# Two weight blocks queued in place of three in the second half of the weight stream, three buffers taken earlier, one instruction for the last sum

## The chip, the cores and the metric

One Trainium2 chip, eight cores, one launch. Each core computes 64 of the 512 output rows and reads all weights for itself. The metric is the device time of the slowest core in microseconds (us).

## The reference, cut to what matters

One layer of a hybrid decoder over 512 tokens behind 16 meta tokens, all in float32: a joint input projection feeds an attention group and a state-space group, both go through one output projection, and a gated MLP with a width-3 convolution follows.

```
for l in range(DEPTH):                       # DEPTH = 1, D_MODEL = 1024, D_FF = 2816
    hn = rms_norm(h, norm_mix_pre[l])
    q_c, kv_c, k_pe, z, xbc, dt_raw = split_cols(hn @ w_in[l], IN_SPLITS)
    attn = mla_group(q_c, kv_c, k_pe, ...)
    ssm = ssd_group(z, xbc, dt_raw, ...)
    mix = jnp.concatenate([rms_norm(attn, attn_out_norm[l]), ssm], axis=-1) @ w_out[l]
    h = h + rms_norm(mix, norm_mix_post[l])
    hn = rms_norm(h, norm_ffn_pre[l])
    h = h + rms_norm(conv_ffn(hn, w_up[l], ffn_conv_w[l], ffn_conv_b[l], w_down[l]), norm_ffn_post[l])
return h[:, N_META:]

def conv_ffn(h, w_up, conv_w, conv_b, w_down):
    u = causal_dwconv(h @ w_up, conv_w, conv_b)
    g, v = jnp.split(u, 2, axis=-1)
    return (jax.nn.silu(g) * v) @ w_down
```

## The kernel before, in words

All weights are cut into 118 blocks, nearly all of 128 x 1024 float32 (512 KB), listed in `STREAM` in the order in which TensorE multiplies them. SyncE (SP) issues one DMA for each block in that order, in `load` (line 396), and TensorE uses them in the same order; `AT[name]` is a block's place in the list. The last 66 blocks are those of the MLP: 44 up blocks (`up0` to `up43`) and 22 down blocks (`dn0` to `dn21`). They come in 11 chunks of four up blocks, and from the fourth chunk on two down blocks stand in each chunk; the last six down blocks, `dn16` to `dn21`, stand alone at the end.

Before it issues block i, SP waits for three things in turn. First, that block i-3 has landed (lines 399 and 400, `QUEUED = 3`), so that at most three blocks are in flight. Second, that the block which held the same buffer before has been multiplied (line 402, `s_used` counts multiplied blocks). Third, for some buffers that were other data before, a wait written into the order of SP (lines 443 to 464): the blocks behind `LATE` = `out5` are `late`, and `late[20:23]` stand behind `s_S` (the attention's last scores), `late[23:-12]` behind `s_ol` (the last latent values, after which the keys' memory is free). Two small DMAs, the last norm's gain, stand ahead of the last 12 blocks.

Which buffer a late block gets is the list `CYCLE` (line 123), which is gone through in turn from `out5` on. Its entries 20 to 23 are the four buffers `KEYS_AT` laid over the keys, so that `dn2` (late number 23) goes to the keys' fourth buffer, and `up18`, `up19` and `dn3` to the buffers that held `uv0`, `out8` and `out9`, which the ring frees as TensorE multiplies them.

TensorE multiplies an up block in 16 matmuls of 128 x 64 by 66 columns and a down block in 4 matmuls by 256 columns; the profile records each float32 matmul as two. At the end of the order of TensorE the down blocks `dn20` and `dn21` are multiplied in two halves of the output each (lines 1643 to 1648), ScalarE squares each half, TensorE sums the squares over the pairs of partitions, ScalarE makes the factor of the norm from it, and VectorE multiplies the output by it and adds the residual, 64 partitions at a time (lines 1189 to 1192). SP writes one half of the output to memory behind the first of these two instructions and ScalarE's queue the other half behind the second (lines 465 and 799).

Of the kernel before, what the change touches and what calls it, by code (L numbers as in the profile page):

```python
# [9 lines left out]
ALU = mybir.AluOpType  # L10
# [9 lines left out]
OWN = SEQ // CORES  # L20
# [51 lines left out]
STREAM = (  # L72
    [("kd", KD * 80, True), ("kv0", D, True), ("kv1", D, True), ("B0", D, True)]
    + [(f"q{i}", 2 * R_Q, False) for i in range(2)] + [("B1", D, True)]
    + [(f"q{i}", 2 * R_Q, False) for i in range(2, 4)]
    + [("C0", D, False), ("C1", D, False), ("uq0", 2 * BANK, False), ("xs0", D, True)]
    + [(f"uq{i}", min(2, 9 - 2 * i) * BANK, False) for i in range(1, 5)]
    + [("uk0", 4 * R_KV, False), ("xs1", D, True), ("uk1", 4 * R_KV, False), ("xs2", D, True)]
    + [b for m in range(3, 5) for b in ((f"z{2 * m - 6}", D, False), (f"xs{m}", D, True), (f"z{2 * m - 5}", D, False))]
    + [(f"xs{m}", D, True) for m in range(5, XT)]  # L80
# [10 lines left out]
AT = {name: i for i, (name, _, _) in enumerate(STREAM)}  # L91
# [7 lines left out]
RING_AT, NORM_AT, QUERY_AT, PART_AT, LENT_AT, WEIGHED_AT, STATE_AT, KEYS_AT, X_AT = (  # L99
    0, RING, RING + 1, RING + 2, RING + 2 + PARTS, RING + 4 + PARTS, RING + 5 + PARTS, RING + 9 + PARTS,  # L100
    RING + 13 + PARTS)
TURN = RING + 2
LATE = AT["out5"]
QUEUED = 3
X_CUTS = ((0, 1), (1, 2), (2, 4), (4, 6), (6, 8))
UP_BANKS = (0, 1, 2, 3)
PIECES = ((0, 256), (256, 512))
# [6 lines left out]
def in_turn(name):  # L114
    r = AT[name] - sum(AT[lent] < AT[name] for lent in LENT)
    return r if r < RING else (r - RING) % TURN


def part_of(name):
# [5 lines left out]
    + [X_AT + x for x in range(8)]  # L125
    + [in_turn("z6"), in_turn("z7"), WEIGHED_AT]
    + [STATE_AT + x for x in range(4)]
    + [KEYS_AT + x for x in range(4)]
    + [(in_turn("z7") + 1 + x) % TURN for x in range(TURN - 4)]
)  # L130
assert len(set(CYCLE)) == len(CYCLE)

# [1 line left out]
def home_at(i):  # L134
    name = STREAM[i][0]
    if name in LENT:
        return LENT_AT + LENT.index(name)
    return in_turn(name) if i < LATE else CYCLE[(i - LATE) % len(CYCLE)]


def held(home, i):
    return [b for b in range(i) if home_at(b) == home]


def layer(nc, x_t, x_win, weights, vectors, skip, gains, cos, sin, rope_win, score_mask, y_t):
    with ExitStack() as ctx:
        def sem(name):
            return ctx.enter_context(nc.semaphore(name))
# [9 lines left out]
        def fixed(name, shape, dt=F32):  # L158
            t = nc.alloc_sbuf_tensor_at(name, shape, dt, offset=top[0])
            top[0] += size(shape, dt)  # L160
            return t
# [6 lines left out]
        def at(name, shape, area, off, dt=F32):  # L168
            assert area[0] + off + size(shape, dt) <= area[1], name
            return nc.alloc_sbuf_tensor_at(name, shape, dt, offset=area[0] + off)  # L170
# [20 lines left out]
        stat = fixed("stat", [P, 32])  # L191
# [59 lines left out]
        y_out = at("y_out", [P, D // 2], A_E1, 4 * TB + 5248)  # L251
# [45 lines left out]
        ps = ctx.enter_context(nc.psum_tensor("ps", [P, 8, BANK], F32))  # L297

        s_x = [sem(f"x_landed_{i}") for i in range(len(X_CUTS))]
        s_land = [sem(f"block_landed_{i}") for i in range(QUEUED + 1)]  # L300
        s_vec, s_tab, s_gain, s_out = (
# [39 lines left out]
        s_h1t, s_down, s_ysq2, s_ylast, s_rlast, s_yo = (  # L341
            sem(n) for n in ("h1_turned", "down_piece_done", "y_piece_squared", "y_squares_summed", "rstd_last",
                             "y_out_ready"))

        def landed(name):
            i = AT[name]
            return s_land[i % (QUEUED + 1)], 16 * (i // (QUEUED + 1) + 1)

        def used(name):
            return s_used, AT[name] + 1  # L350
# [34 lines left out]
        ST_NM, ST_DEN, ST_RDEN, ST_LAST, ST_EPS = 0, 6, 12, 18, 24  # L385
        eps = stat[:, ST_EPS:ST_EPS + 1]

        def col(c, n=P):
            return stat[0:n, c:c + 1]
# [4 lines left out]
        @block.sync  # L394
        def _(sp):
            def load(name):
                i = AT[name]
                h = home_at(i)
                if i >= QUEUED:
                    sp.wait_ge(*landed(STREAM[i - QUEUED][0]))  # L400
                if held(h, i):
                    sp.wait_ge(s_used, held(h, i)[-1] + 1)
                elif h == RING - 1:
                    sp.wait_ge(s_sqadd, 3)
                elif h == NORM_AT:
                    sp.wait_ge(s_kvt, KKV)
                    sp.wait_ge(s_mask, 1)
                elif h == QUERY_AT:
                    sp.wait_ge(*used("uq4"))
                elif h == LENT_AT:  # L410
                    sp.wait_ge(s_cb, 1)
                elif h == LENT_AT + 1:
                    sp.wait_ge(*used("uk1"))
                sp.dma_start(home[h][:, 0:STREAM[i][1]], weights[name]).then_inc(s_land[i % (QUEUED + 1)], 16)

            def load_x(c):
                a, b = X_CUTS[c]
                sp.dma_start(x32[:, a:b, :], x_t[:, a:b, :]).then_inc(s_x[c], 16)

            def load_table(out, table):  # L420
                sp.dma_start(out, table).then_inc(s_tab, 16)

            load("kd")
            load_x(0)
            sp.dma_start(vec[:, :], vectors).then_inc(s_vec, 16)
            load("kv0")
            load_x(1)
            load_x(2)
            load("kv1")
            load_x(3)  # L430
            load_x(4)
            load("B0")
            load_table(mask32[:, :], score_mask)
            load_table(rot_1[0:ROPE, :], cos)
            load_table(rot_1[ROPE:P, :], sin)
            load_table(rot_2[0:ROPE, :], sin)
            load_table(rot_2[ROPE:P, :], cos)
            load_table(skip_b[:, :], skip.broadcast_to([WIN, SH]))
            load_table(gain_rows[:, :], gains[0:1, :].rearrange("a (k p) -> (a k) p", p=P))
            for name, _, _ in STREAM[AT["B0"] + 1:LATE]:  # L440
                load(name)

            late = [name for name, _, _ in STREAM[LATE:]]
            sp.wait_ge(*used("xs5"))
            load(late[0])
            for name in late[1:15]:
                load(name)
            sp.wait_ge(s_st, XT)
            load(late[15])
            sp.wait_ge(s_y, 1)  # L450
            for name in late[16:20]:
                load(name)
            sp.wait_ge(s_S, RT)
            for name in late[20:23]:
                load(name)
            sp.wait_ge(s_ol, RT)
            for name in late[23:-12]:
                load(name)
            sp.wait_ge(s_x2, 4)
            for h in range(2):  # L460
                sp.dma_start(gain_l[h * OWN:(h + 1) * OWN, :],
                             gains[1:2, h * BANK:(h + 1) * BANK].broadcast_to([OWN, BANK])).then_inc(s_gain, 16)
            for name in late[-12:]:
                load(name)
            sp.wait_ge(s_yo, 1)
            sp.dma_start(y_t[:, 0:BANK], y_out[0:OWN, :]).then_inc(s_out, 16)
            sp.wait_ge(s_out, 32)

        @block.gpsimd
        def _(pool):  # L470
# [44 lines left out]

            for c in range(len(X_CUTS)):
                pool.wait_ge(s_x[c], 16)
# [11 lines left out]
        def _(act):  # L529
# [266 lines left out]
            step(sc.activation(col(ST_LAST + 4), ps[:, 5, 0:1], ACT.Ln, scale=1.0 / D, bias=eps))  # L796
            done()
            sc.activation(col(ST_LAST + 4), col(ST_LAST + 4), ACT.Exp, scale=-0.5).then_inc(s_rlast, 1)
            act.wait_ge(s_yo, 2)
            act.dma_start(y_t[:, BANK:], y_out[OWN:P, :]).then_inc(s_out, 16)  # L800

        @block.vector
        def _(dve):
            ve = nc.vector
# [6 lines left out]
            def done():  # L811
                dve.wait_ge(s_dve, n[0])
# [373 lines left out]
            dve.wait_ge(s_rlast, 1)  # L1186
            dve.wait_ge(s_h1t, 1)
            done()
            for h in range(2):
                rows_h = slice(h * OWN, (h + 1) * OWN)  # L1190
                ve.scalar_tensor_tensor(y_out[rows_h, :], y_out[rows_h, :], stat[rows_h, ST_LAST + 4:ST_LAST + 5],
                                        ps[rows_h, 4, :], ALU.mult, ALU.add).then_inc(s_yo, 1)

        @block.tensor
        def _(pe):
# [564 lines left out]
```

## Time and profile before

| | us |
|---|---|
| median of 3 runs | 279.8 (279.07 to 280.43) |
| the profiled execution, whole | 280.58 |
| its span on core 2, the slowest | 278.8 |
| spans of the eight cores | 273.0 to 278.8 |
| TensorE busy on core 2 | 254.2 (91%) |
| VectorE, ScalarE busy | 146.4, 91.0 |
| moved by DMA | 64.99 MB, mean 233 GB/s |

All times below are those of core 2 where no other core is named, and count from the start of its span. From 0 to about 190 us the projections, the attention and the state-space part run, with the output projection at their end, and from 198 to 273 us the MLP. The span ends with the write of the output.

### The profile page before, as it was taken

The page shows a single profiled execution, that of the slowest core. Times are in us where ns is not written, and L with a number is a line of the kernel's source. Part 1 is how long each engine was busy: PE and PEld are TensorE (multiplying, and loading weights), DVE is VectorE, ACT ScalarE, POOL GpSimd, SP SyncE. Part 2 cuts the span into 40 slices and gives each one's busy share as a digit, 9 for nine tenths or more (in the row PEclk, how much of TensorE's full clock was granted, in tenths as well). Part 3 has the DMA queues.
Part 4 walks back from the last instruction along what each step waited for, and adds up shares of the span by engine and source line. Part 5 has one row for each costly group of instructions (what it writes and reads, how often), then busy time and mean ns, then how long its engine had stood idle before and what let it go on. Part 6 is the DMA issues. An engine that isn't in the chain of part 4 may idle for free.

```text
span 278.8 us, 9189 instructions; the slowest of 8 cores (273.0 to 278.8 us)
## 1 busy us (share of the span) xinstructions
PE 254.2 (91%) x4107; PEld 235.2 (84%) x4107; DVE 146.4 (52%) x302; ACT 91.0 (33%) x193; POOL 11.4 (4%) x33
## 2 busy tenths in 40 slices
PE   8699999899998899999999999997978988899892
PEld 8699988899988899999778667997877878888781
DVE  2587479981577885875553420211604555444333
ACT  3560451351544233222232342101105433222242
POOL 8131000000000000100000000000000000000000
PEclk9989999999999999999999999999979999999997
DMA  6999986887059997233998852688977889989701
GB/s 166 290 239 261 278 289 211 264 307 257 0 151 311 291 327 246 79 135 127 296 328 282 305 200 105 213 267 275 312 226 280 264 292 290 296 289 288 246 4 38
DMA packets 18705, 64.99 MB, mean 233 GB/s; under 512 B 2208, under 2 KB 2344, under 8 KB 18666
## 3 DMA queue, kind: packets, MB, share of 16 engines
q1 hardware_dynamic: 18586, 64.28, 71.2%
q8 instruction: 32, 0.52, 0.8%
q10 hardware_dynamic: 80, 0.13, 0.2%
q14 instruction: 7, 0.06, 0.1%
HBM read 64.14 MB, written 0.26 MB: 231 GB/s over the span
## 4 chain that ended last, share of the span: by engine, by line
PE 77%; DVE 8%; issue 5%; ACT 4%; DMA 3%; SPq 1%; DVEq 0%; ACTq 0%
PE ps L1223 27%; PE ps L1215 8%; PE ps L1216 7%; PE ps L1217 7%; PE ps L1615 7%; PE ps L1485 4%; PE ps L1456 3%; PE ps L1204 3%; DMA x<-x_t_d 3%; PE ps L1399 3%; DVE conv L897 3%; PE ps L1457 2%; PE ps L1330 1%; PE ps L1232 1%; DVE xpad L879 1%
## 5 line engine op out<-in xcount | busy, mean ns | idle before, releaser
L1215 PE MATMUL ps<-x_hi,weights_hi 128*128 128x264 f32 (+1 forms) x208 | 62.1, 299 | 2.2 <-DVE weights_lo L817 1.6
L1216 PE MATMUL ps<-x_lo,weights_hi 128*128 128x264 f32 (+1 forms) x208 | 59.7, 287 | 0.0
L1217 PE MATMUL ps<-x_hi,weights_lo 128*128 128x264 f32 (+1 forms) x208 | 59.5, 286 | 0.0
L1223 PEld LDWEIGHTS ps<-x,block 128*64 128x64 f32 x1408 | 47.5, 141 | 10.3 <-issue 8.9
L1223 PE MATMUL ps<-x,block 128*64 128x66 f32 x1408 | 48.4, 226 | 7.9 <-issue 7.9
L1215 PEld LDWEIGHTS ps<-x_hi,weights_hi 128*128 128x128 f32 (+1 forms) x208 | 39.1, 188 | 3.3 <-DVE weights_lo L817 1.8
L1216 PEld LDWEIGHTS ps<-x_lo,weights_hi 128*128 128x128 f32 (+1 forms) x208 | 39.2, 188 | 0.1
L1217 PEld LDWEIGHTS ps<-x_hi,weights_lo 128*128 128x128 f32 (+1 forms) x208 | 39.0, 188 | 0.0
L897 DVE SCALAR_TENSOR_TENSOR conv<-xpad,halved_taps,conv 128x528 f32<-128x528 f32 x30 | 23.0, 767 | 5.3 <-ACT conv L620 4.5
L1615 PE MATMUL ps<-block,act 128*64 128x256 f32 x176 | 23.2, 380 | 1.1 <-issue 1.1
L817 DVE TENSOR_TENSOR weights_lo<-block,weights_hi 128x1024 fp32r<-128x1024 f32 (+1 forms) x13 | 15.5, 1190 | 14.6 <-ACT weights_hi L546 14.6
L1160 DVE SCALAR_TENSOR_TENSOR ffn_conv<-up,halved_gate_taps,ffn_conv 128x64 f32<-128x64 f32 x44 | 10.6, 281 | 17.7 <-ACT ffn_conv L778 17.4
L546 ACT ACTIVATE weights_hi<-block 128x1024 fp32r<-128x1024 f32 (+1 forms) x13 | 13.4, 1029 | 12.3 <-PE ps L1217 7.4
L1615 PEld LDWEIGHTS ps<-block,act 128*64 128x64 f32 x176 | 14.3, 137 | 3.3 <-issue 1.2
L778 ACT ACTIVATE ffn_conv<-up,halved_gate_taps 128x64 f32<-128x64 f32 x22 | 8.5, 432 | 19.0 <-DVE up L1150 19.0
L1223 PE MATMUL ps<-x_window_normed,block 128*64 128x66 f32 (+1 forms) x416 | 14.4, 225 | 0.0
L1223 PEld LDWEIGHTS ps<-x_window_normed,block 128*64 128x64 f32 x416 | 13.0, 137 | 1.5 <-issue 0.5
L1232 PE MATMUL ps<-ones 128*128 128x128 f32 x82 | 12.5, 317 | 1.0 <-POOL stat L481 1.0
L1150 DVE TENSOR_TENSOR up<-ps,rstd_ffn 128x264 f32<-128x264 f32 x11 | 4.7, 429 | 15.9 <-PE ps L1223 8.2
L1485 PE MATMUL ps<-probs_t,kv_tok 128*64 128x106 f32 (+3 forms) x200 | 12.3, 262 | 0.8 <-ACT probs_t L714 0.8
L1232 PEld LDWEIGHTS ps<-ones 128*128 128x128 f32 x82 | 11.8, 229 | 1.1 <-POOL stat L481 1.0
L1485 PEld LDWEIGHTS ps<-probs_t,kv_tok 128*64 128x64 f32 (+1 forms) x200 | 9.4, 135 | 3.8 <-issue 0.9
(232 smaller groups left out, 341.0 us busy)
## 6 DMA issues: line engine op xcount, KB each, us to landing
block<-w_up_d SPq DMA_DIRECT2D x44, 512.0 KB, 5.6
block<-w_dn_d SPq DMA_DIRECT2D x22, 512.0 KB, 5.5
block<-w_out_d SPq DMA_DIRECT2D x16, 512.0 KB, 4.9
block<-w_xs_d SPq DMA_DIRECT2D x8, 512.0 KB, 5.7
block<-w_z_d SPq DMA_DIRECT2D x8, 512.0 KB, 6.1
block<-w_uq_d SPq DMA_DIRECT2D x4, 512.0 KB, 6.2
x<-x_t_d SPq DMA_DIRECT2D x3, 528.0 KB, 12.0
block<-w_q_d SPq DMA_DIRECT2D x4, 384.0 KB, 7.8
```

Source lines behind the costliest of these rows:

```text
L546: sc.activation(whi[part_at(j)][:, 0:w], block_of(name), ACT.Copy).then_inc(s_hi, 1)
L778: sc.activation(cv[b % 2][:, i, :], u32[b % 2][:, i, HALO:WIN], ACT.Identity, scale=w, bias=bias)\
L817: ve.tensor_tensor(lower_of(name), block_of(name), whi[part_at(j)][:, 0:STREAM[AT[name]][1]].bitcast(F32), ALU.subtract).then_inc(s_lo, 1)
L897: ins = ve.scalar_tensor_tensor(conv[b][:, :], xpad[b][:, t:t + TOK], tap(t), conv[b][:, :], ALU.mult, ALU.add)
L1160: ins = ve.scalar_tensor_tensor(cv[b % 2][:, i, :], u32[b % 2][:, i, t:t + OWN], w, cv[b % 2][:, i, :], ALU.mult, ALU.add)
L1215: mm(out, hi[:, w], xhi[:, k, c0:c1], start=k == 0, stop=False)
L1216: mm(out, hi[:, w], xlo[:, k, c0:c1], start=False, stop=False)
L1217: ins = mm(out, lo[:, w], xhi[:, k, c0:c1], start=False, stop=k == KD - 1)
L1223: ins = mm(ps[h * HP:(h + 1) * HP, bank, col0:col0 + n], w[:, h * HP:(h + 1) * HP], moving, start=first, stop=last, skip_group_check=True)
L1232: mm(ps[:, bank, 0:P], ones[:, :], ones[:, :], start=True, stop=True)
L1485: ins = mm(ps[h * HP:(h + 1) * HP, 5, ct * w:(ct + 1) * w], kv_tok[0:k, t, c:c + HP], probs_t[r % 2][0:k, t, 0:w], start=ct == 0 and t == ...
L1615: ins = mm(ps[h * OWN:(h + 1) * OWN, 6 + p, 0:c1 - c0], act_t[:, j, :], w[:, h * BANK + c0:h * BANK + c1], start=j == 0, stop=j == KF - 1)
```

## The change

Three edits. From `up20` on, SP waits for block i-2 in place of i-3, so that at most two blocks are in flight. In `CYCLE` the buffers of `uv0`, `out8` and `out9` are put ahead of the keys' fourth one, and the order of SP follows: `dn2`, `up18` and `up19` now stand in front of the wait for `s_ol` and take these buffers, and `dn3` is the first block behind it. The last sum is one instruction over 128 partitions, and the two output DMAs both wait for it.

```diff
+FEWER = AT["up20"]
...
-    + [KEYS_AT + x for x in range(4)]
-    + [(in_turn("z7") + 1 + x) % TURN for x in range(TURN - 4)]
+    + [KEYS_AT + x for x in range(3)]
+    + [in_turn(name) for name in ("uv0", "out8", "out9")]
+    + [KEYS_AT + 3]
+    + [(in_turn("out9") + 1 + x) % TURN for x in range(TURN - 7)]
...
                 if i >= QUEUED:
-                    sp.wait_ge(*landed(STREAM[i - QUEUED][0]))
+                    sp.wait_ge(*landed(STREAM[i - QUEUED + (i >= FEWER)][0]))
...
             sp.wait_ge(s_S, RT)
-            for name in late[20:23]:
+            for name in late[20:26]:
                 load(name)
             sp.wait_ge(s_ol, RT)
-            for name in late[23:-12]:
+            for name in late[26:-12]:
                 load(name)
...
-            act.wait_ge(s_yo, 2)
+            act.wait_ge(s_yo, 1)
             act.dma_start(y_t[:, BANK:], y_out[OWN:P, :]).then_inc(s_out, 16)
...
-            for h in range(2):
-                rows_h = slice(h * OWN, (h + 1) * OWN)
-                ve.scalar_tensor_tensor(y_out[rows_h, :], y_out[rows_h, :], stat[rows_h, ST_LAST + 4:ST_LAST + 5],
-                                        ps[rows_h, 4, :], ALU.mult, ALU.add).then_inc(s_yo, 1)
+            ve.scalar_tensor_tensor(y_out[:, :], y_out[:, :], col(ST_LAST + 4), ps[:, 4, :], ALU.mult, ALU.add)\
+                .then_inc(s_yo, 1)
```

## Rows read from the trace of the kernel before

**Rows 1.** Spans and granted clock of the cores.

```profile
core 0: 278.5 us, clock 0.980
core 2: 278.8 us, clock 0.982
```

**Rows 2.** The page: engines' busy time, count; DMA queue; costliest groups.

```profile
PE 254.2 (91%) x4107; PEld 235.2 (84%) x4107; DVE 146.4 (52%) x302; ACT 91.0 (33%) x193; POOL 11.4 (4%) x33
...
q8 instruction: 32, 0.52, 0.8%
...
L897 DVE SCALAR_TENSOR_TENSOR conv<-xpad,halved_taps,conv 128x528 f32<-128x528 f32 x30 | 23.0, 767 | 5.3 <-ACT conv L620 4.5
```

**Rows 3.** PE's waits, 176 to 279 us: waited for, us, times, longest.

```profile
PE ps L1223 <- issue: 9.6, 9, 2.3
```

**Rows 4.** The chain that ended last, in order: start, us, what.

```profile
201.57 2.35 issue
203.92 4.86 PE ps L1223 x106
208.78 0.37 PE ps L1630 x2
209.15 4.47 PE ps L1223 x148
213.62 1.33 issue
```

**Rows 5.** DMA queues from 212.4 to 213.6 us: packets, MB, share.

```profile
q8 instruction: 1, 0.02, 4.9%
```

**Rows 6.** DMA queues from 265.9 to 267.2 us.

```profile
q8 instruction: 1, 0.02, 5.7%
```

**Rows 7.** SP's waits, 160 to 180 us, then 180 to 262 us.

```profile
SPq L414 <- PE ps L1485: 8.2, 1, 8.2
...
SPq L414 <- DMA block<-w_up_d: 36.4, 26, 3.0
```

**Rows 8.** SP's issues in order of time, core 2: start, us, how many.

```profile
175.27 0.33 SPq L414 DMA_DIRECT2D block<-w_dn_d  x1
...
180.73 0.33 SPq L414 DMA_DIRECT2D block<-w_dn_d  x1
...
249.03 11.00 SPq L414 DMA_DIRECT2D block<-w_dn_d  x7
```

**Rows 9.** The same, core 0.

```profile
176.82 0.33 SPq L414 DMA_DIRECT2D block<-w_dn_d  x1
```

**Rows 10.** Issues from 175 to 260 us: how many, size, median us to landing.

```profile
block<-w_up_d SPq DMA_DIRECT2D x26, 512.0 KB, 5.7
```

**Rows 11.** Single issues: 123.2, 180.7, 162.4 and 259.7 us, with their landing.

```profile
block<-w_out_d SPq DMA_DIRECT2D x1, 512.0 KB, 3.9
...
block<-w_dn_d SPq DMA_DIRECT2D x1, 512.0 KB, 4.5
...
block<-w_dn_d SPq DMA_DIRECT2D x1, 512.0 KB, 4.7
...
block<-w_dn_d SPq DMA_DIRECT2D x1, 512.0 KB, 6.1
```

**Rows 12.** PE in order of time, 163 to 177 us: y_block(9), last latent values.

```profile
171.85 1.15 PE L1223 MATMUL ps<-z_silu_gain,block 128*64 128x66 f32 x32
172.84 2.40 PE L1485 MATMUL ps<-probs_t,kv_tok 128*64 128x104 f32 x40
```

**Rows 13.** Engines by stretch: busy, then PEclk, DMA share, GB/s.

```profile
204.00:208.00 4.00, 4.00 (x88) 4.00 (x90) 0.00 (x0) 0.00 (x0) 0.00 (x0) 0.61 0.67 225
```

**Rows 14.** The end of the span in order of time.

```profile
267.48 5.34 PE L1615 MATMUL ps<-block,act 128*64 128x256 f32 x46
...
274.56 1.53 DVE L1191 SCALAR_TENSOR_TENSOR y_out<-y_out,stat,ps 64x512 f32<-64x512 f32 x2 [0.77 <-ACT stat L798]
...
276.12 0.55 ACTq L800 DMA_DIRECT2D y_own_d<-y_out  x1
```

## The prediction, made before the changed kernel was run

> **What bounds the kernel now.** I read the cores first: 0 and 2 are the slowest and end within 0.3 us of each other [rows 1]. The page shows TensorE busy for 91% of the span [rows 2], so I asked for PE's waits in the part that the change touches. No engine and no transfer stands there: the MLP's matmuls lose 9.6 us in nine gaps to "issue", which means that nothing in the trace released them [rows 3]. The chain in order of time gives the pattern. Between the gap at 201.57 and the one at 213.62 lie 106 + 2 + 148 = 256 matmuls [rows 4], each with its weight load, so 512 instructions. The page has 32 packets of a queue called instruction, 0.52 MB, so 16 KB each, against 4107 + 4107 TensorE instructions, or one packet for 257 of them [rows 2]. So TensorE's program comes in over the same DMA engines as the weights, 128 matmuls and their loads at a time, and a gap falls on every second such border here. A packet lies in 212.4 to 213.6 us, and the gap that began at 213.62 ends at 214.95, some 1.35 us behind it [rows 4, 5]. I take the gaps for program that came late.
>
> Why late: 128 matmuls behind 203.92 is about 209.7 us (the 148 matmuls from 209.15 run at 0.030 us each, and 20 of them are left to count). There the border in between was crossed, and from there the next packet can be asked for. It runs no earlier than 212.4, at least 2.7 us later, with three 512 KB blocks queued. The last packet runs behind the crossing at 264.90 (the end of the last gap, 263.78 + 1.12), when the weights' queue is nearly empty, and it starts at 265.9 to 266.0, so 1.0 us later [rows 6]. So 1.7 us of the delay is waiting behind weights. From the border at 209.7 to the end of the gap go 5.2 us, and the 128 matmuls in between lasted 3.9 (209.7 to 213.62), more where down blocks are among them. Less 1 us of delay, and most gaps close.
>
> The second reading is the stream. SP spends the MLP waiting for blocks to land (36.4 us on up blocks alone, 26 times, from 180 to 262 us) [rows 7], and never for a buffer. The last seven issues go from 249.03 to 260 us; `dn21` leaves at 259.7 and takes 6.1, so it lands at 265.8 [rows 8, 11]. Its first matmul is three half blocks ahead of the end of PE's last row, 272.82 [rows 14]: 5.34 us for 46 of the 48 records of six blocks is 0.9 for a block and 0.45 for a half, so 271.5. The stream has 5.7 us to spare at its end, and more before that. Now TensorE is the bound, through its own program, and the stream is second by 5.7 us.
>
> **Fewer queued.** What it gives: the 9.6 us of gaps from 188 us on, less what stays. With one block in place of two ahead of the newest, I estimate the delay near 2.0 us, between the 1.0 of the empty queue and the 2.7, which leaves perhaps 2 us of gaps; TensorE could reach `dn21` at about 263.5. It may also spare a low clock: behind the gap of 2.35 us the granted clock of 204 to 208 us is 0.61, where 1 is 2.4 GHz and half of it the lower level, so 0.39 of 4 us, 1.6 us, went there [rows 4, 13]. What it costs: with three in flight a block takes 5.7 us from issue to landing [rows 10], and 42 blocks from `dn3`'s landing (180.73 + 4.5 = 185.2) to 265.8 went at 1.92 us each. With two in flight the period is half of the time from issue to landing, and that time is what I don't know. No stretch of this trace holds two in flight for long. The nearest rows: 3.9 us for a block that left with an empty queue in a quiet stretch, 4.5 for `dn3` with two others on the way, 4.7 for `dn1` [rows 11]. So the period lies between 1.95 and 2.35 us. I take 4.2 us and 2.10, nearer to the lower end, as a block in the new order meets only one other. Each 0.1 us in the period is 4.2 us at the end.
>
> By the Trainium skill, "DMA: Bandwidth & Descriptors", section "Queues, rings and completion order", a DMA engine goes round its queues packet by packet, so that a program packet would wait for one packet of weights and not for all that are queued. By that rule the delay doesn't depend on the number of blocks queued, and the sum would be that of the third rival below. The 1.0 and 2.7 us of rows 4 to 6 speak against it, but the first is from an empty queue, which the rule allows for too.
>
> **Three places earlier.** SP now sits 8.2 us in front of `dn2` until the last latent values are done, 172.84 + 2.40 = 175.24 [rows 7, 12], and then issues `dn2`, `up18`, `up19` from 175.27 on, and `dn3` only at 180.73, when `dn2` has landed [rows 8]. After the change these three need `uv0`, `out8` and `out9` multiplied. `uv0` and `out8` are ahead of `out9`, which is done at 171.85 + 1.15 = 173.0 [rows 12], so `up19` leaves at 173.0 and `dn3` at 175.3, behind its wait. It lands at about 179.6 (4.3 us, with one or two others on the way) in place of 185.2. The head start is 5.6 us. SP has nothing else behind the moved wait than the weights. The buffers behind are no new wait: `up20` needs `out10`, which TensorE has done some 1 us behind 175.2, and SP comes there only at 177.
>
> **The last sum.** Two instructions of 0.76 us (1.53 for both) become one over the same 512 columns; the page's instruction of the same kind over 128 partitions and 528 columns takes 0.767 us [rows 2], so one over all 128 costs what one over 64 did; 0.76 is removed, and the DMA at 276.12 leaves at 275.35 [rows 14]. Both output DMAs now start together; I bound that at 0 to 0.3 us lost and take 0.75 us gained.
>
> **The sum.** `dn3` at 179.6, 42 periods of 2.10 are 88.2, so `dn21` lands at 267.8. That is behind 263.5, where TensorE would be, so the stream becomes the bound at the end. Then 0.1 us and three halves of 0.45, and, as TensorE would have waited often by then, a chance of the lower clock for them (1.3 us more, I take half): its last matmul ends at 269.9 in place of 272.8. With the 0.75 core 2 ends 3.7 us earlier, at 275.1. The slowest core is another: core 0 gets its late blocks 1.55 us after core 2 (176.82 against 175.27) [rows 8, 9], and the stream decides now, so 276.6, 2.2 us under 278.8. The profiled execution took 280.58, 0.8 over the median; from 280.6 come 278.4 and, on the scale of the median, 277.6 us.
>
> **The rivals.** (1) The stream is too slow: slower than before. One mechanism, the time from issue to landing with two in flight, and one place, the last down blocks. It decides from a period of 2.15 us (equal) and 2.19 us (281.2 us, 0.5% slower) on; with the 4.7 us of `dn1` the period is 2.35 and the time 277.6 + 42 x 0.25 = 288. With 4.45 us it is 283. For it: `dn3` and `dn1` in rows 11 are both above 4.3. Against it: both had more than one other block on the way or just landed. (2) Both sides cancel: period 2.12 to 2.19, 278.4 to 281.2 us. (3) The change doesn't relieve the program: the packets come as late as before. Then TensorE is at `dn21` at 271.5 as now, the stream at 267.8 is hidden, and only the 0.75 of the last sum is left: 279.0 us. (4) The stream keeps up with a period below 2.0: the end is then TensorE's or close to it, 273 us and less.
>
> By the Trainium skill, "Runtime: NRT & Kernel Launch", section "Instruction fetch mechanics", program comes in blocks of 16 KiB or 256 instructions and the fetch is mostly hidden. The block size agrees with the 16 KB and 257 of rows 2; that it is hidden does not, with 9.6 us of gaps in rows 3.
>
> **How the numbers follow.** Forecast 0.48 (period 2.0 to 2.12), rival 1 0.19, rival 2 0.15, rival 3 0.12, rival 4 0.06. A measurement of this kernel can tell about 0.5%, 1.4 us, from no change. Faster by more than that: 0.48 + 0.06 = 0.54. Within it: 0.15 + 0.12 = 0.27. Slower: 0.19. The range from 273 to 282 us leaves out rival 4 and the worse two thirds of rival 1, together under 0.2; it is periods of 1.99 to 2.20.
>
> **What would show it.** In the profile after: at most two blocks in flight from 177 us on and a median of 4.2 us to landing; `dn2` issued at 167 to 168 and `dn3` at 175.3 us; the "issue" gaps from 188 us on down from 9.6 to some 2 us; in their place waits of PE for down blocks' DMA near 260 to 268 us; one VectorE instruction of 0.76 us at the end and both output DMAs within 0.1 us. A median above 4.4 us makes the forecast wrong on the slow side; gaps as before, with the last block landed well ahead of its use, are rival 3; and a TensorE that never waits for a block is rival 4.

## The result: slower by 3.8%

The changed kernel takes 291.06 us (median of 4 runs, 290.11 to 293.31) against 280.12 for the one before beside it, a ratio of 1.0378 with a 95% interval of 1.0334 to 1.0422. Predicted were 277.6 us and a range of 273 to 282. In some executions of any kernel the cores of one die run at a lower clock and take longer; medians and ratios here leave those out. The profiled execution spans 291.6 us on core 0, and the other cores 285.7 to 288.6. All readings of the changed kernel below are of core 0; its lines stand 1 to 3 further down in the code than before (L1224 is L1223 of before, L1616 is L1615).

From the page of the changed kernel: busy time, the engines and the clock in 40 slices, and the chain that ended last.

```profile
PE 259.4 (89%) x4107; PEld 235.2 (81%) x4107; DVE 145.8 (50%) x301; ACT 90.9 (31%) x193; POOL 12.0 (4%) x33
...
PE   8699999899997999999999999979979999764673
...
PEclk9889999999999999999999999999999999959967
...
PE 45%; DMA 40%; DVE 8%; ACT 4%; issue 1%; SPq 1%; ACTq 0%; DVEq 0%
```

The chain of before was matmuls (77% TensorE, 3% DMA). Now 37% of it are DMAs of weights, one behind the other from the issue of `dn3` at 175.43 us on, and 3% the first loads of `x`. The waits of PE from 176 us on say where (waited for, us, times, longest), the answer to [rows 3]:

```profile
PE ps L1616 <- DMA block<-w_dn_d: 7.5, 9, 2.1
PE ps L1224 <- DMA block<-w_up_d: 5.9, 4, 2.7
PE ps L1224 <- issue: 5.3, 6, 1.7
```

The gaps of late program are 5.3 us on this core, where they were 9.6 on core 2 before and 8.7 on core 0, and 13.4 us of waits for blocks came in their place, all behind 245 us. Before, no core had one. The chain from 265 us on, in order of time (start, us, what):

```profile
265.10 5.02 DMA block<-w_dn_d
...
270.14 3.92 DMA block<-w_dn_d
...
274.08 4.55 DMA block<-w_dn_d
...
278.64 4.54 DMA block<-w_dn_d
283.19 0.04 issue
283.23 2.75 PE ps L1616 x12
```

Each DMA starts 0.02 us behind the landing of the one two places before it; so two blocks every 3.9 to 5.0 us, and nothing else on the way. The last one lands at 283.19 and the three half blocks behind it take 2.75 us, 0.23 us a record. Before it was 0.116 (5.34 us for 46) [rows 14]. From 283.2 to 286 us the granted clock is 0.55. The stretches ahead have a mean below 1 too (busy, PEclk, DMA share, GB/s; two stretches of the changed kernel):

```profile
245.00:272.00 27.00, 17.99 (x374) 15.31 (x371) 8.59 (x35) 5.34 (x16) 0.00 (x0) 0.87 0.74 223
272.00:287.00 15.00, 10.06 (x60) 4.97 (x56) 1.43 (x4) 2.44 (x6) 0.00 (x0) 0.77 0.53 172
```

TensorE was busy for two thirds of these 42 us (17.99 + 10.06), with its waits for blocks in between. A grant between 0.5 and 1 is a mixture of the two levels, 1.2 and 2.4 GHz.

The start of the late blocks went as the second edit says. SP's issues in order of time and, below, the wait for the last latent values that has taken the place of the 8.2 us of [rows 7]:

```profile
167.54 0.33 SPq L417 DMA_DIRECT2D block<-w_dn_d  x1
171.57 2.01 SPq L417 DMA_DIRECT2D block<-w_up_d  x2
175.43 0.33 SPq L417 DMA_DIRECT2D block<-w_dn_d  x1
179.83 1.57 SPq L417 DMA_DIRECT2D block<-w_up_d  x2
```

```profile
SPq L417 <- PE ps L1486: 1.8, 1, 1.8
```

The block of 175.43, `dn3`, takes 5.6 us and lands at 181.0. And the end, the answer to [rows 14]:

```profile
287.71 0.75 DVE L1192 SCALAR_TENSOR_TENSOR y_out<-y_out,stat,ps 128x512 f32<-128x512 f32 x1 [0.77 <-ACT stat L801]
288.48 0.52 SPq L469 DMA_DIRECT2D y_own_d<-y_out  x1
288.49 0.56 ACTq L803 DMA_DIRECT2D y_own_d<-y_out  x1
```

### The profile page after: what moved, and what is told of

Read it like the earlier page. It is cut to its first block, busy times and chain, and to the rows that moved or that the text cites. A ratio compares the mean times of both kernels' runs of the same rounds, so it can differ in the third digit from the quotient of the medians.

```text
span 291.6 us, 9188 instructions; the slowest of 8 cores (285.7 to 291.6 us)
## 1 busy us (share of the span) xinstructions
PE 259.4 (89%) x4107; PEld 235.2 (81%) x4107; DVE 145.8 (50%) x301; ACT 90.9 (31%) x193; POOL 12.0 (4%) x33
## 4 chain that ended last, share of the span: by engine, by line
PE 45%; DMA 40%; DVE 8%; ACT 4%; issue 1%; SPq 1%; ACTq 0%; DVEq 0%
DMA block<-w_up_d 20%; DMA block<-w_dn_d 17%; PE ps L1216 7%; PE ps L1217 7%; PE ps L1218 7%; PE ps L1224 5%; PE ps L1486 4%; PE ps L1457 3%; PE ps L1205 3%; DMA x<-x_t_d 3%; PE ps L1400 2%; DVE conv L900 2%; PE ps L1458 2%; PE ps L1331 1%; PE ps L1616 1%
## 5 line engine op out<-in xcount | busy, mean ns | idle before, releaser
L1224 PEld LDWEIGHTS ps<-x,block 128*64 128x64 f32 x1408 | 46.7, 141 | 12.4 <-issue 7.4
L1224 PE MATMUL ps<-x,block 128*64 128x66 f32 x1408 | 47.6, 226 | 9.2 <-DMA block<-w_up_d 5.9
L1616 PE MATMUL ps<-block,act 128*64 128x256 f32 x176 | 26.7, 423 | 7.5 <-DMA block<-w_dn_d 7.5
L1616 PEld LDWEIGHTS ps<-block,act 128*64 128x64 f32 x176 | 13.7, 147 | 13.6 <-issue 7.3
L549 ACT ACTIVATE weights_hi<-block 128x1024 fp32r<-128x1024 f32 (+1 forms) x13 | 13.4, 1028 | 11.7 <-PE ps L1218 6.8
L1224 PE MATMUL ps<-x_window_normed,block 128*64 128x66 f32 (+1 forms) x416 | 14.7, 225 | 0.7 <-issue 0.7
L1224 PEld LDWEIGHTS ps<-x_window_normed,block 128*64 128x64 f32 x416 | 13.2, 137 | 2.4 <-issue 1.5
L1153 DVE TENSOR_TENSOR up<-ps,rstd_ffn 128x264 f32<-128x264 f32 x11 | 4.7, 430 | 17.6 <-PE ps L1224 13.4
```

What stands on the lines that cost most here:

```text
L549: sc.activation(whi[part_at(j)][:, 0:w], block_of(name), ACT.Copy).then_inc(s_hi, 1)
L1224: ins = mm(ps[h * HP:(h + 1) * HP, bank, col0:col0 + n], w[:, h * HP:(h + 1) * HP], moving, start=first, stop=last, skip_group_check=True)
L1616: ins = mm(ps[h * OWN:(h + 1) * OWN, 6 + p, 0:c1 - c0], act_t[:, j, :], w[:, h * BANK + c0:h * BANK + c1], start=j == 0, stop=j == KF - 1)
```

## The experiments

Two theories went in. **S**: the stream of blocks sets the end, since with two in flight a block comes every 2.4 us. **P**: the moved places cost the time. Beside them stood a question that the result left open, whether late program has to do with the number of blocks queued at all. Every ratio is to the kernel before on the same chip in the same hours. That kernel's median moved from 280.1 to 282.1 us between chips, so ratios are compared and not times.

| | ratio | 95% interval |
|---|---|---|
| the whole change | 1.0378 | 1.0334 to 1.0422 |
| e1, only two queued | 1.0497 | 1.0460 to 1.0533 |
| e2, only the places | 0.9986 | 0.9959 to 1.0013 |
| e3, only the last sum | 1.0012 | 0.9979 to 1.0045 |
| e4, places and last sum | 0.9958 | 0.9932 to 0.9984 |
| e5, two queued for 12 blocks | 0.9900 | 0.9837 to 0.9963 |
| e12, the same again | 0.9921 | 0.9888 to 0.9954 |
| e11, for 6 blocks | 0.9926 | 0.9895 to 0.9957 |
| e9, for 24 blocks | 1.0079 | 1.0031 to 1.0128 |
| e10, for every second block | 1.0190 | 1.0144 to 1.0235 |
| e13, for 12 blocks, without places | 1.0019 | 0.9984 to 1.0053 |
| e7, four queued | 1.0325 | 1.0047 to 1.0603 |
| e8, one queued | 1.26 (353.24 / 280.4, one run) | none |

### One part at a time: e1 to e4

e1 is the kernel before with this alone:

```diff
+FEWER = AT["up20"]
-                    sp.wait_ge(*landed(STREAM[i - QUEUED][0]))
+                    sp.wait_ge(*landed(STREAM[i - QUEUED + (i >= FEWER)][0]))
```

> The wait for block i-2 from up20 on alone; the buffers' order and the last sum are those of before. Theory S (the stream sets the end: with two in flight a block takes 4.75 us from issue to landing, a period of about 2.4 us, and the end is dn3's landing plus 42 periods): without the head start of 5 to 7 us and without the 0.75 us of the last sum it is slower than the whole change, 296 to 298 us, and TensorE waits for blocks for 18 us or more. Rival P (another part, the moved places, costs the time, for instance by what the earlier blocks collide with in the attention): 278 to 283 us.

Measured: 295.5 us against 281.0, 4.97% slower, and worse than the whole change. P has fallen: without the places it is slower, not faster. The other 1.2% is 3.4 us, what the head start and the last sum give back; I had expected 5 to 7.

e2 is the kernel before with the edits of `CYCLE` and of the slices of `late`:

```diff
+    + [in_turn(name) for name in ("uv0", "out8", "out9")]
+    + [KEYS_AT + 3]
...
-            for name in late[20:23]:
+            for name in late[20:26]:
```

> The three places and the order of SP alone. Theory S: TensorE's late program sets the end, the stream has 5.7 us to spare before and some 11 us after, dn21 lands near 260 us and nothing is gained: 279.5 to 280.6 us. Rival P (the earlier blocks cost): 282 us or more.

Measured: 280.8 against 281.0, no difference (0.9986, and the interval holds 1). SP's last seven issues, to be held against the last of [rows 8]:

```profile
242.97 12.00 SPq L416 DMA_DIRECT2D block<-w_dn_d  x7
```

They begin 6 us earlier than before (on the slowest core of each) and the time is the same: where TensorE sets the end, a head start of the stream is worth nothing.

e3 has the last sum alone:

```diff
-            for h in range(2):
-                rows_h = slice(h * OWN, (h + 1) * OWN)
-                ve.scalar_tensor_tensor(y_out[rows_h, :], ...).then_inc(s_yo, 1)
+            ve.scalar_tensor_tensor(y_out[:, :], y_out[:, :], col(ST_LAST + 4), ps[:, 4, :], ALU.mult, ALU.add)\
+                .then_inc(s_yo, 1)
```

> The last sum as one instruction alone. One instruction of 0.76 us is removed from the end of the chain: 0.5 to 0.8 us faster than before. If the two output DMAs hinder each other when they start together, 0 to 0.4 us faster.

Measured: 281.8 against 281.0, a ratio of 1.0012 with 0.9979 to 1.0045. The 0.75 us that I expected is 0.27%, a ratio of 0.9973, and the interval does not hold it. The two output DMAs do start together:

```profile
277.03 0.52 SPq L466 DMA_DIRECT2D y_own_d<-y_out  x1
277.04 0.56 ACTq L800 DMA_DIRECT2D y_own_d<-y_out  x1
```

The traces say what became of the 0.75 us. From the issue of the later output DMA to the end of the span go 2.7 us before, on all eight cores (276.12 to 278.8 on core 2), and 3.06 to 3.16 us in e3, where both leave at once (277.04 to 280.2 on this core). From TensorE's last matmul, the one that sums the squares, to the end of the span go 4.83 us before and 4.45 in the mean of e3's cores, 4.46 in the changed kernel's. So the last sum gives 0.38 us, or 0.14%, and the interval holds that. The other half is lost because the two writes together take longer, and my bound for that, 0 to 0.3 us, was a little too low.

e4 is e2 and e3 together, that is the whole change with three in flight to the end.

> The whole change without the wait for i-2: three blocks in flight to the end. Theory S: 279.3 us (before less the 0.75 of the last sum), TensorE never waits for a block, gaps of late program as before (9 to 12 us). Rival P: as slow as the whole change less a little, 288 us or more.

Measured: 280.1 against 281.0, faster by 0.4% (0.2 to 0.7%). Against e4, the whole change adds one thing, the wait for block i-2, and goes from 0.9958 to 1.0378. That wait is the loss, and all of it.

### What a block costs by the number in flight: e8 and e7

Both are e4 with another number from `up20` on, one block or four:

```diff
-                    sp.wait_ge(*landed(STREAM[i - QUEUED][0]))
+                    sp.wait_ge(*landed(STREAM[i - QUEUED + 2 * (i >= FEWER)][0]))
```

```diff
-QUEUED = 3
+QUEUED = 4
+MORE = AT["up20"]
...
-                if i >= QUEUED:
-                    sp.wait_ge(*landed(STREAM[i - QUEUED][0]))
+                if i >= 3:
+                    sp.wait_ge(*landed(STREAM[i - QUEUED + (i < MORE)][0]))
```

> The same with one block in flight from up20 on. It measures what a block takes from issue to landing alone while the MLP runs. If the 4.75 us with two in flight are a fixed 4.0 us and some waiting behind the other block: 3.9 to 4.2 us, a period of as much, and 350 to 362 us in all. If the time is mostly waiting for shared bandwidth (rival): 2.4 to 3 us, and 285 to 315 us. The gaps of late program are nearly all gone in both.

> Places and last sum as in the change, but from up20 on four blocks in flight (wait for i-4). If the program packets wait behind all queued blocks: their delay rises by some 1.3 us more, the gaps from 9.6 to 20 us or so, and the kernel is slower than before, 286 to 296 us. If a packet waits only for a turn among the queues (rival R), delay and time are as with three, 279 to 281 us. For the stream: if its rate with three is limited by the engines, a block takes 7.3 us to land and the period stays at 1.8; if by latency, the period falls to 1.4.

The issues and their median us to landing, of e8 from 184 to 255 us, of the changed kernel in the same stretch, and of e7 from 184 to 235 (its stream ends earlier):

```profile
block<-w_up_d SPq DMA_DIRECT2D x13, 512.0 KB, 3.6
block<-w_dn_d SPq DMA_DIRECT2D x6, 512.0 KB, 4.0
```

```profile
block<-w_up_d SPq DMA_DIRECT2D x20, 512.0 KB, 4.6
block<-w_dn_d SPq DMA_DIRECT2D x10, 512.0 KB, 5.1
```

```profile
block<-w_up_d SPq DMA_DIRECT2D x19, 512.0 KB, 6.7
block<-w_dn_d SPq DMA_DIRECT2D x10, 512.0 KB, 6.6
```

With the 5.7 of [rows 10] for three, the series is 3.7, 4.8, 5.7, 6.7 us for one, two, three, four in flight: 2.7 us and 1.0 for every block, the own one among them. The period is about that over the number. Counted out of the rows it is 71 / 19 = 3.7 us with one, 71 / 30 = 2.4 with two, and 51 / 29 = 1.8 with four; with three it was 1.92. From `dn3`'s landing to `dn21`'s, over the eight cores, it is 3.7 to 3.9, 2.35 to 2.43, 1.80 to 1.92 and 1.67 to 1.73 us. e8 came out as its fixed time would have it (353.2 us, where 350 to 362 were expected). Of the two pictures that I gave e7 neither holds as it stands. The fourth block still shortens the period a little, and the DMA engines are then busy for 0.98 of the time, so it is close to their limit. They were for 0.87 with three (before, the same stretch) and for 0.44 with one (a stretch of e7, then one of e8; the last three numbers are PEclk, DMA share and GB/s):

```profile
184.00:235.00 51.00, 42.23 (x991) 39.86 (x989) 18.08 (x63) 12.28 (x32) 0.00 (x0) 0.85 0.98 307
```

```profile
184.00:255.00 71.00, 58.73 (x1424) 52.49 (x1424) 27.79 (x102) 17.83 (x48) 0.00 (x0) 0.86 0.44 136
```

Now the program. PE's waits from 184 to 255 us in e8, and those for "issue" from 176 us on in core 0 of e7:

```profile
PE ps L1224 <- DMA block<-w_up_d: 7.4, 5, 2.1
PE ps L1616 <- DMA block<-w_dn_d: 4.4, 2, 2.9
PE ps L1224 <- issue: 0.4, 1, 0.4
```

```profile
PE ps L1224 <- issue: 14.1, 8, 2.4
PE ps L1616 <- issue: 1.1, 1, 1.1
```

A TensorE that waits for blocks uses up its program slowly, and gaps can vanish for that reason alone. So e8's 0.4 us show nothing, and the fair stretch is the one from 176 to 245 us, in which no core waits for a block by more than 0.2 us in the other kernels. Beside the gaps there (sum of a core, mean of eight, lowest and highest) stands the delay of the program itself. At the same matmuls in every kernel, 127 or 128 apart, TensorE's gaps begin; from its crossing of such a border to the start of the next packet of the queue called instruction it takes, as the median of all borders and cores in the stretch:

| blocks queued | kernel | gaps, us | border to packet, us |
|---|---|---|---|
| one | e8 | 0.4 (0 to 1.5), beside 7.9 of waits for blocks | 0.9 |
| two | the whole change | 2.4 (1.2 to 5.3) | 1.7 |
| three | before | 8.0 (6.4 to 9.3) | 2.9 |
| three | e2 | 6.2 (2.4 to 8.6) | 2.9 |
| three | e3 | 6.0 (1.6 to 13.3) | 2.8 |
| three | e4 | 7.4 (5.5 to 9.5) | 2.9 |
| four | e7 | 13.2 (10.4 to 15.5) | 4.1 |

The gaps of single cores scatter, and so do single delays, but the medians of the delay hardly do: each block queued adds 0.8 to 1.2 us to it, where it adds 1.0 to the landing of the next block. That shows the mechanism on which the change rests, and with it the reading of the gaps in the prediction; its estimate of a delay near 2.0 us with two queued was right. It is not shown whether the number of blocks or the busy share of the DMA engines, which rises with it, makes the delay. The prediction had weighed a rule of the Trainium skill ("DMA: Bandwidth & Descriptors", section "Queues, rings and completion order"), that a DMA engine goes round its queues packet by packet. A delay that doesn't depend on the number of blocks queued, as the prediction drew from it, does not agree with the 1.7, 2.9 and 4.1 us.

e7 is 3.3% slower than before (0.5 to 6%), and its PE waits for no block. The gaps, 5 us more in the mean of its cores, are the larger part of that. A low clock has its share too: its slowest core, 6, ends at 288.4 us with a mean granted clock of 0.936, and the six cores at 0.977 or more end at 278.8 to 284.3, where before ends at 273.0 to 278.8. I had expected 20 us of gaps, and from 176 us on there are 14.3 in the mean.

### How many blocks may wait: e5, e9, e11, e12, e13

e5 is e4 with the wait for block i-2 on 12 of the 42 blocks; e9 has 24 and e11 has 6, each from `up20` on. e12 is e5 again.

```diff
+TWO = range(AT["up20"], AT["up28"])
-                    sp.wait_ge(*landed(STREAM[i - QUEUED][0]))
+                    sp.wait_ge(*landed(STREAM[i - QUEUED + (i in TWO)][0]))
```

> The whole change, but only 12 blocks (up20 to dn7) wait for block i-2; from up28 on i-3 again. Theory S: the stream loses 12 x 0.55 = 7 us of the 15 us that it has to spare with the places moved, so dn21 lands near 263 us and TensorE doesn't wait; meanwhile the program packets of some 29 us come 1.3 us earlier each, 5 of them, so 2 to 4 us of gaps are gone: 276 to 278.5 us. Rival G (fewer late packets give TensorE nothing, something else fills the gaps): 279.5 to 281 us.

> The same with 24 blocks. Theory S: the stream loses 24 x 0.55 = 13 us, dn21 lands near 269 to 270 us, about where TensorE comes to it: 277.5 to 280.5 us, little or nothing better than with 12 blocks, and the first waits of TensorE for blocks appear at the end. Rival G: 279.5 to 281 us with no such waits.

> Two in flight for 6 blocks (up20 to up25) only. Theory S: the stream is far from the end (dn21 lands near 260 us), 2 or 3 program packets of TensorE come earlier: 0.3 to 1.0% faster than before, between e4 (0.4%) and e5 (1.0%).

> The kernel of e5_two_for_12 once more, beside its neighbours: 0.5 to 1.5% faster than before if the first measurement holds.

Measured: 1.0% and 0.8% faster with 12, 0.7% with 6, and 0.8% slower with 24, where I had expected no loss. The chain of e9 ends as that of the whole change does:

```profile
260.20 5.97 DMA block<-w_dn_d
...
266.18 5.55 DMA block<-w_dn_d
271.73 0.04 issue
271.77 2.56 PE ps L1616 x12
```

and e12's has no DMA of a block in its end: PE's waits from 176 us on are these alone, beside 0.6 us for ScalarE.

```profile
PE ps L1224 <- issue: 7.9, 6, 3.9
PE ps L1616 <- issue: 0.7, 1, 0.7
```

So between 12 and 24 blocks the stream becomes the bound, as S has it. What 6 or 12 give beyond e4's 0.4% is not shown: the intervals of e4, e5, e11 and e12 overlap, and the gaps in e12's profile (8.6 us, and 8.6 in the mean of its cores) are no smaller than in e4's (8.0, and 7.8 in the mean); e5's mean is 7.7. I had expected 2 to 4 us of gaps fewer. From 176 to 205 us, where the 12 blocks are held back, they are fewer: 1.0 us in the mean of e12's cores and 1.1 in e5's, against 3.3 in e4's. Behind it, with three queued again, they are more, 7.6 and 6.6 against 4.5, and why is not shown.

e13 is e5 without the moved places.

> e5_two_for_12 without the moved places: the stream has no head start. Theory S: it has 5.7 us to spare and loses 12 x 0.55 = 6.6 us, dn21 lands near 272 us where TensorE would be at 268: 0.5% faster to 0.5% slower than before, and slower than e5 by 1 to 4 us, with waits of PE for the last down blocks. Rival (the places are of no use): as fast as e5.

Measured: no difference to before (1.0019), 1% above e12 on the same chip, and the chain ends in a block that lands at 272.5, where the kernel before has it at 265.8 (start, us, what):

```profile
267.31 5.21 DMA block<-w_dn_d
272.52 0.04 issue
272.56 1.54 PE ps L1614 x12
```

Here the places are worth 1%. Alone, in e2, they were worth nothing: a head start pays only where the stream is the bound.

### Every second block: e10

```diff
+                    sp.wait_ge(*landed(STREAM[i - QUEUED + (i >= FEWER and i % 2 == 0)][0]))
```

> Places and last sum as in the change; from up20 on every second block waits for block i-2, the others for i-3. Theory S: 21 of the 42 blocks cost 0.55 us more, so the stream ends near 268 us, just ahead of TensorE, and the late program is relieved over the whole MLP: 276 to 280 us on the scale of 280 before, 0 to 1.4% faster. If what counts is the longest wait (a block that waits for i-2 also holds the next one), the period is nearer to 2.4 and it is 0.5% or more slower.

Measured: 1.9% slower. The first of the two expectations missed, the second holds. SP's issues show it (start, us, how many):

```profile
219.54 0.33 SPq L417 DMA_DIRECT2D block<-w_up_d  x1
219.96 0.41 SPq L417 DMA_DIRECT2D block<-w_dn_d  x1
223.39 0.80 SPq L417 DMA_DIRECT2D block<-w_up_d  x2
227.66 0.33 SPq L417 DMA_DIRECT2D block<-w_dn_d  x1
228.08 4.63 SPq L417 DMA_DIRECT2D block<-w_up_d  x2
```

A block that waits for i-2 holds the next one, which waits for the same block; they leave as a pair 0.4 us apart, at 219.5, 223.4 and 227.7, one pair in 3.9 to 4.7 us. From `dn3`'s landing to `dn21`'s the period is 2.24 to 2.35 us over the cores, against 2.35 to 2.43 in the whole change and 1.78 to 1.85 in e4. So holding back every second block cost the stream not half of what holding back all costs, but some four fifths. In time, measured from e4, it cost 2.3%, and the whole change 4.2%.

## Why the prediction was wrong, point by point

**The step that failed** is the price of a block with two in flight. I took 4.2 us from issue to landing and a period of 2.10 us; it was 4.6 for up blocks and 5.1 for down blocks, and 2.43 us a block on core 0: from `dn3`'s landing at 181.0 to `dn21`'s at 283.2, 42 blocks. The rest of the sum closes on that. My sum for core 0 was `dn3` at 179.6 + 1.55 = 181.2, `dn21` at 181.2 + 88.2 = 269.4, the end at 276.6. Measured: 181.0, 283.2, 291.6. Of the 15.0 us too many, 42 x 0.33 = 13.9 are the period and 1.1 the end behind the last block. There I had put in half of the cost of the low clock and all of it came (2.75 us for three half blocks), 0.7 us more, and the last sum gave 0.38 us in place of 0.75.

**Why it was mis-sized.** The rows for it were there. One block alone took 3.9 us and three in flight 5.7 [rows 10, 11]. Halfway between is 4.8, a period of 2.4 us, and 277.6 + 42 x 0.30 = 290.2 us. I argued from "meets only one other" to a value near that of the lone block, which needs the second block to cost less than the third. e8 and e7 show that each costs the same 1.0 us. The two rows at 4.5 and 4.7 us, which I discounted because more blocks were on their way, were nearer to the truth than the row I leaned on.

**Rival 1** is what happened, in its place and by its mechanism: waits for the last down blocks, and a break-even at a period of 2.15 us. It got a chance of 0.19, and at 4.7 us its price was 288.

**What held.** TensorE's gaps are late program, and they depend on the number of blocks queued (the table of delays above), so rival 3 fell. I expected some 2 us left of 9.6; it was 5.3 on core 0 and 1.2 to 3.2 on the seven others. The head start came: `dn2` left at 167.5 us on core 0 for 167 to 168. On core 2, for which the sum was made, `dn3` left at 173.5 us for 175.3. That core 0's landed within 0.2 us of the sum is luck: by the sum it leaves at 176.85 and takes 4.3 us, and it left at 175.43 and took 5.6. Core 0 is the slowest in part for the reason forecast: its `dn3` leaves 1.4 to 2.7 us after those of the others, and its period is the longest too (2.43 us of 2.35 to 2.43). `up20` left at 179.8 and not at 177, because `up19` took 6.6 us. The last sum is one instruction of 0.75 us and both output DMAs leave within 0.01 us, but its worth in time is half of what I took (e3).

**Where the gain went.** Some 7 us of TensorE's gaps were won in the mean of the cores (9.3 to 2.4), 5.6 of them ahead of 245 us (8.0 to 2.4), and none of it reached the end: the chain is DMAs from `dn3` on, 2.4 us a block, and behind some 250 us TensorE, which multiplies a block in 0.9, waits for them. The 5.7 us that the stream had to spare, and the 5.6 of the head start, would have paid for a period of 2.19 on core 2, and of 2.15 on core 0 with its later start.

**Versions that beat both kernels** are e5 (1.0% faster than before, 0.4 to 1.6%), run again as e12 (0.8%, 0.5 to 1.1%), and e11 (0.7%). e4, with three queued to the end, is 0.4% faster than before, and that the others beat it is not shown.

## What to carry to other kernels

In this kernel the price of a queue's depth lay on a straight line between two points that the trace before had, a block alone and a block at the present depth. The period is that time over the depth, and it is to be multiplied by every block behind the point of change before any saving elsewhere is counted. Where a deep queue delays something else on the same engines, thin it for no more blocks than the stream has time to spare for. Here, with the moved places, 12 cost nothing and 42 cost 4%, and that 12 gain something is not shown. And a head start, or any other gain of an engine with time to spare, is worth nothing until that engine is the bound.

## What the runs showed of the hardware that was not expected

The time from issue to landing of a 512 KB block grew by the same 1.0 us for each block queued, from one to four: 3.7, 4.8, 5.7 and 6.7 us, while the DMA engines' busy share went from 0.44 to 0.98. With one in flight it was the same 3.6 to 4.0 us in the MLP as the 3.9 of a quiet stretch [rows 11]. The packets of TensorE's program were delayed by nearly as much for each block queued: 0.9, 1.7, 2.9 and 4.1 us from the border to the packet. Two output DMAs that leave together end 3.06 to 3.16 us behind their issue (e3), where the later of two issued 0.8 us apart ended 2.7 us behind its own. And a rule that holds back every second block cost 1.9%, where 24 blocks held back in a row cost 0.8%.
